# Second layer's self-attention: three value products stand behind the next scores on TensorE

## The chip, the cores and the metric

The kernel runs on one core of a Trainium2 chip. The metric is the device time of one execution in microseconds (us), median over several executions; lower is better. The engines of the core are TensorE (PE in the profile, with its weight loads as PEld), VectorE (DVE), ScalarE (ACT), GpSimd (POOL) and SyncE (SP), which issues most DMAs.

## The reference, cut to what matters

The program is a two-layer decoder trunk over 512 tokens of width 1024. Each layer is a token mixer, a cross-attention into 256 memory tokens and a gated feed-forward network, each behind a norm and with a residual add. The change lies in the mixer of the second layer: grouped-query attention over a causal band of 128 keys, 16 query heads of 64 on 2 key heads, with a learned sink per head in the denominator.

```
def swa_sink_mixer(h, cos, sin, w_qkv, b_qkv, sinks, w_out, b_out):
    proj = h @ w_qkv + b_qkv
    q, k, v = split(proj)                      # 16 query heads, 2 key and value heads, 64 wide
    q, k = partial_rope(q), partial_rope(k)
    s = (q . k) * hd ** -0.5, masked to 0 <= distance <= 127
    m = maximum(max(s), sink)
    e = exp(s - m)
    p = e / (sum(e) + exp(sink - m))
    return (p @ v) @ w_out + b_out
```

## The kernel before, in words

The order of the work is written out by hand for each engine as one straight list; the engines meet only at semaphores. Each engine takes its own list strictly in order, so an instruction that waits holds up all that stands behind it on that engine.

The attention works on 8 pairs of heads, `p` 0 to 7; head `n` is `2p + e`. The 512 tokens are 4 blocks of 128, cut into two chunks `c` (blocks 0 and 1, blocks 2 and 3). For each pair the steps are these.

- `window_scores(p, c)` on PE writes the scores of one chunk, both heads, into one PSUM bank per head. These two banks are the same for every pair and chunk, so it waits until `window_maxima` of the chunk before has read them (`s_max`).
- `window_maxima(p, c)` on DVE adds the mask, takes the maxima and copies the scores into SBUF. `window_exps(p, c)` on ACT makes the exponentials and their sums, `window_denominator(p)` on DVE the reciprocals, `normalise_window(p, e)` on POOL the product.
- `window_turns(p, e, c)` on PE transposes the blocks of one head and chunk (3 blocks in chunk 0, 4 in chunk 1) into one PSUM bank per chunk. It waits for the normalised head (`s_prob`) and until the turn before it in that bank has been copied out.
- `window_copied(p, e)` copies that bank to SBUF: DVE takes chunk 0, ACT takes chunk 1. There are three homes for these copies (`prob_t`, head `n` uses `n % 3`). So from head 3 on it first waits, in `s_head`, until the value product of pair `(n - 3) // 2` has been made: head 5, which is `window_copied(2, 1)`, waits for `window_values(1)`.
- `window_values(p)` on PE is the value product, 28 matmuls of both heads; it counts up `s_head`. `output(wn, p, p)` splits its result into a high part (ACT, writes `f_hi`, waits for `s_head`) and a low part (DVE, writes `f_lo`).

Between these PE does `keys_half(j, e)`, 12 matmuls of the memory keys that the next cross-attention needs, and later the output projection. DVE also makes low halves of weights (`w_lo`, line 1469), POOL their high halves (`w_hi`, line 709). The last two query tiles get their rotary part late: DVE rotates them (`rotate_pack(2)`), then ACT issues two DMAs (`spread(2)`, line 2559) that put them back, and `window_scores(6, 0)` waits for both.

The orders of the other engines around the change are: on DVE `window_copied(2, 0)`, `window_maxima(4, 0)`, `output` 0, `window_copied(2, 1)`, `window_denominator(3)`, `window_maxima(4, 1)`, `w_lo`, `output` 1, `window_copied(3, 0)`, `window_denominator(4)`, `window_maxima(5, 0)`, `rotate_pack(2)`, `window_copied(3, 1)`, `window_maxima(5, 1)`. On ACT `spread(2)`, `window_exps(5, 0)`, `output` 3, `window_exps(5, 1)`, `window_exps(6, 0)`, `window_copied(4, 0)`. On POOL `normalise_window(3, 0)`, `w_hi`, `normalise_window(3, 1)`, `normalise_window(4, 0)`.

Lines in the profile: 1270 is a score matmul, 1286 a turn, 1299 a value product, 1082, 1085 and 1086 are `keys_half`; 1916 is `window_maxima`, 1925 and 1926 `window_denominator`, 1934 and 2581 the copies on DVE and ACT, 2571 the exponentials, 698 the normalisation, 2366 and 1620 `output` on ACT and DVE.

Of the kernel before, what the change touches and what calls it, by code (L numbers as in the profile page):

```python
# [191 lines left out]
def trunk(nc, x, mem, w_in, w_gates, w_out0, w_qkv, w_out1, xa_wq, xa_wkv, xa_wo, w_gate_up, w_down,  # L192
          vectors, gains, mask0, mask1, rope_cos, rope_sin, identity, out):
    ctx = ExitStack()
    with ctx:
# [584 lines left out]
        def _(pe):  # L780
# [287 lines left out]
            def memory_keys(l, units, halves=(0, 1)):  # L1068

                a, u0 = (mx, UNIT0["mixer"] + Y_UNITS) if l == 0 else (wn, UNIT0["window"] + Q_UNITS)  # L1070
                for j in units:
                    pe.wait_ge(s_ml, DB * l + 2 * j + 2)
                    pe.wait_ge(s_lo, u0 + j + 1)
                    half = (u0 + j) % SLOTS
                    for m in [2 * e + i for e in halves for i in range(2)]:
                        o = ps[:, a["k_banks"][m // 2], (m % 2) * M:(m % 2 + 1) * M]
                        for kk in range(2):
                            k = 2 * j + kk
                            mh, ml = mem_hi[l][:, k, :], mem_lo[l][:, k, :]
                            whi, wlo = w_hi[:, half, kk, P * m:P * (m + 1)], w_lo[:, half, kk, P * m:P * (m + 1)]  # L1080

                            ins = pe.matmul(o, whi, mh, start=k == 0 and m % 2 == 0, stop=False, skip_group_check=True)
                            if m == 0 and kk == 0:
                                ins.then_inc(s_used, 1)
                            pe.matmul(o, whi, ml, start=False, stop=False, skip_group_check=True)
                            ins = pe.matmul(o, wlo, mh, start=False, stop=k == DB - 1, skip_group_check=True)
                        if j == 3 and m % 2:
                            ins.then_inc(a["s_filler"], 1)
# [151 lines left out]
            for l in (0, 1):  # L1240
                if l:
# [17 lines left out]
                    def window_scores(p, c):  # L1259
                        if c == 0:  # L1260
                            pack_ = 0 if p < 3 else 1 if p < 6 else 2
                            pe.wait_ge(s_spread[pack_], SPREAD1[pack_])
                        x_ = 2 * p + c
                        if x_:
                            pe.wait_ge(wn["s_max"], 2 * x_)
                        for i in wn["chunks"][c]:
                            c0 = wn["start"][i] - wn["base"][c]
                            for e in range(2):
                                r = slice(HD * e, HD * e + HD)
                                ins = pe.matmul(ps[:, wn["s_banks"][e], c0:c0 + wn["wide"][i]],  # L1270
                                                q1[r, p, i * P:(i + 1) * P],
                                                k1[r, p // 4, P * wn["first"][i]:P * (i + 1)], start=True, stop=True)
                                if i == wn["chunks"][c][-1]:
                                    ins.then_inc(wn["s_scores"], 1)

                    def window_turns(p, e, c):
                        n = 2 * p + e
                        k = 2 * n + c
                        if k == 0:
                            pe.wait_ge(s_v1, 1)  # L1280
                        if c == 0:
                            pe.wait_ge(wn["s_prob"], n + 1)
                        if k >= 2:
                            pe.wait_ge((wn["s_pt_dve"], wn["s_pt_act"])[c], n)
                        for x_, (i, j, src) in enumerate(wn["blocks"][c]):
                            ins = pe.transpose(ps[:, wn["t_banks"][c], P * x_:P * (x_ + 1)], wn["prob"][n][:, src:src + P],  # L1286
                                               ident[:])
                        ins.then_inc(wn["s_turned"], 1)

                    def window_values(p):  # L1290
                        pe.wait_ge(wn["s_pt_dve"], 2 * p + 2)
                        pe.wait_ge(wn["s_pt_act"], 2 * p + 2)
                        if p >= 2:
                            pe.wait_ge(wn["s_o_lo"], p - 1)
                        blocks = [b for c in wn["blocks"] for b in c]
                        for x_, (i, j, src) in enumerate(blocks):
                            for e in range(2):
                                n = 2 * p + e
                                ins = pe.matmul(ps[HD * e:HD * e + HD, wn["o_banks"][p % 2], P * i:P * (i + 1)],  # L1299
                                                v1[:, j, HD * (p // 4):HD * (p // 4) + HD], wn["prob_t"][n][:, src:src + P],  # L1300
                                                start=x_ == 0, stop=x_ == len(blocks) - 1)
                        ins.then_inc(wn["s_head"], 1)
# [4 lines left out]
                    def keys_half(j, e):  # L1307
                        if j == 0:
                            pe.wait_ge(s_qkv1, 9 + e)
                        memory_keys(1, (j,), (e,))  # L1310
# [39 lines left out]
                    window_turns(2, 0, 0)  # L1350
                    window_scores(4, 0)
                    window_turns(2, 0, 1)
                    window_values(1)
                    window_turns(2, 1, 0)
                    window_scores(4, 1)
                    window_turns(2, 1, 1)
                    keys_half(1, 1)
                    window_values(2)
                    window_turns(3, 0, 0)
                    window_scores(5, 0)  # L1360
                    window_turns(3, 0, 1)
                    window_turns(3, 1, 0)
                    keys_half(2, 0)
                    window_turns(3, 1, 1)
                    window_scores(5, 1)
                    keys_half(2, 1)
                    window_values(3)
                    window_turns(4, 0, 0)
                    window_turns(4, 0, 1)
                    window_scores(6, 0)  # L1370
                    keys_half(3, 0)
                    window_turns(4, 1, 0)
                    window_scores(6, 1)
# [1495 lines left out]
```

## Time and profile before

| what | value |
|---|---|
| time, median of 3 runs | 1294.56 us (1294.43 to 1294.66) |
| time of the profiled execution | 1293.95 us |
| its span | 1292.2 us |
| PE busy | 1285.0 us, 99% |
| PE weight loads busy | 1115.3 us, 86% |
| DVE busy | 916.1 us, 71% |
| ACT busy | 537.4 us, 42% |
| POOL busy | 251.6 us, 19% |

The span runs from the first to the last instruction of the program. PE is busy in nearly all of it, the other engines in part. The shares are means over stages of different make; the attention of the second layer is the stretch from about 751 to 834 us.

### The profile page before, as it was taken

Reading aid. Unit: us, or ns where it says so; the run is one execution under the profiler, and the core shown is the slowest. Engines: PE = TensorE matmul, PEld = TensorE weight load, DVE = VectorE, ACT = ScalarE, POOL = GpSimd, SP = SyncE. Lnnn points to the kernel's source line nnn. Section 1 sums busy time; section 2 is a strip of 40 time slices with the busy share of each in tenths; the row PEclk is TensorE's granted clock in tenths of the full one; section 3 lists DMA queues with packets and bytes.
Section 4 is the critical chain, followed back from the end, with each engine's and each line's share of the span. In section 5 each row is a group of like instructions: output and inputs, shape, how many; then the busy total and the mean of one; then the engine's idle time right before and its main releaser. Section 6 shows DMA issues by size and latency. Waiting matters only on the chain.

```text
span 1292.2 us, 19977 instructions
## 1 busy us (share of the span) xinstructions
PE 1285.0 (99%) x7548; PEld 1115.3 (86%) x7548; DVE 916.1 (71%) x1461; ACT 537.4 (42%) x1130; POOL 251.6 (19%) x290
## 2 busy tenths in 40 slices
PE   9999999999999999999999999999999999999998
PEld 8888778888888998899988878888888998899986
DVE  7988856346689984388955778557789983489842
ACT  6347455124533560055612347425433650166512
POOL 0222254212322002100021226423321002000020
PEclk9999999999999999999999999999999999999999
DMA  7334322232433423333323341133333333333232
GB/s 249 102 95 114 92 71 92 82 98 82 129 89 97 126 83 98 98 115 100 104 92 114 106 118 57 50 98 98 99 98 98 115 98 92 98 122 99 83 98 98
DMA packets 96846, 130.73 MB, mean 101 GB/s; under 512 B 5329, under 2 KB 62161, under 8 KB 96753
## 3 DMA queue, kind: packets, MB, share of 16 engines
q1 hardware_dynamic: 94976, 127.29, 32.1%
q10 hardware_dynamic: 1776, 2.18, 0.6%
q8 instruction: 60, 0.98, 0.3%
q14 instruction: 34, 0.27, 0.1%
HBM read 124.67 MB, written 2.10 MB: 98 GB/s over the span
## 4 chain that ended last, share of the span: by engine, by line
PE 97%; issue 1%; DVE 1%; DMA 0%; POOL 0%; ACT 0%; SPq 0%; DVEq 0%; POOLq 0%; ACTq 0%
PE ps L787 18%; PE ps L791 18%; PE ps L790 18%; PE ps L956 8%; PE ps L955 8%; PE ps L954 8%; PE ps L1441 1%; PE ps L1440 1%; PE ps L1437 1%; PE ps L1270 1%; PE ps L1286 1%; PE ps L1299 1%; PE ps L1159 1%; PE ps L839 1%; PE ps L847 1%
## 5 line engine op out<-in xcount | busy, mean ns | idle before, releaser
L709 POOL TENSOR_SCALAR w_hi<-raw 128x1024 fp32r<-128x1024 f32 x156 | 178.7, 1146 | 938.9 <-PE ps L956 366.8
L1469 DVE TENSOR_TENSOR w_lo<-raw,w_hi 128x1024 fp32r<-128x1024 f32 x161 | 204.1, 1273 | 181.9 <-POOL w_hi L709 178.4
L787 PE MATMUL ps<-f_hi,w_hi 128*128 128x512 f32 x720 | 281.0, 390 | 0.2 <-DVEq L1865 0.2
L791 PE MATMUL ps<-f_hi,w_lo 128*128 128x512 f32 x720 | 280.2, 389 | 0.0
L790 PE MATMUL ps<-f_lo,w_hi 128*128 128x512 f32 x720 | 280.2, 389 | 0.0
L955 PE MATMUL ps<-zq_lo,quad_hi 128*128 128x256 f32 x896 | 253.6, 283 | 0.0
L954 PE MATMUL ps<-zq_hi,quad_hi 128*128 128x256 f32 x896 | 253.5, 283 | 0.0
L955 PEld LDWEIGHTS ps<-zq_lo,quad_hi 128*128 128x128 f32 x896 | 172.0, 192 | 0.2
L954 PEld LDWEIGHTS ps<-zq_hi,quad_hi 128*128 128x128 f32 x896 | 172.0, 192 | 0.2
L787 PEld LDWEIGHTS ps<-f_hi,w_hi 128*128 128x128 f32 x720 | 135.2, 188 | 28.6 <-DVEq L1865 0.4
L791 PEld LDWEIGHTS ps<-f_hi,w_lo 128*128 128x128 f32 x720 | 135.2, 188 | 28.3
L790 PEld LDWEIGHTS ps<-f_lo,w_hi 128*128 128x128 f32 x720 | 135.2, 188 | 27.7
L956 PE MATMUL ps<-zq_hi,quad_v_lo 128*128 128x256 f32 x512 | 144.9, 283 | 0.0
L787 PE MATMUL ps<-z_hi,w_hi 128*128 128x512 f32 x304 | 120.5, 397 | 0.0
L791 PE MATMUL ps<-z_hi,w_lo 128*128 128x512 f32 x304 | 118.5, 390 | 0.0
L790 PE MATMUL ps<-z_lo,w_hi 128*128 128x512 f32 x304 | 118.4, 389 | 0.0
L956 PE MATMUL ps<-zq_hi,quad_raw_lo 128*128 128x256 f32 x384 | 108.7, 283 | 0.0
L2689 ACT ACTIVATE quad_hi<-quad_raw 128x512 fp32r<-128x512 f32 x96 | 57.3, 621 | 113.9 <-DMA quad_raw<-in_w_gate_up 113.0
L956 PEld LDWEIGHTS ps<-zq_hi,quad_v_lo 128*128 128x128 f32 x512 | 98.3, 192 | 0.0
L2108 DVE TENSOR_TENSOR quad_v_lo<-quad_v,quad_hi 128x512 fp32r<-128x512 f32 x128 | 87.8, 688 | 3.0 <-ACT quad_hi L2689 3.0
L2108 DVE TENSOR_TENSOR quad_raw_lo<-quad_raw,quad_hi 128x512 fp32r<-128x512 f32 x96 | 63.9, 686 | 24.2 <-ACT quad_hi L2689 24.0
L2689 ACT ACTIVATE quad_hi<-quad_v 128x512 fp32r<-128x512 f32 x128 | 74.1, 623 | 13.5 <-DVE quad_v L2103 13.4
(270 smaller groups left out, 2042.8 us busy)
## 6 DMA issues: line engine op xcount, KB each, us to landing
quad_raw<-in_w_gate_up SPq DMA_DIRECT2D x64, 512.0 KB
raw<-in_w_down SPq DMA_DIRECT2D x44, 512.0 KB
raw<-in_w_gate_up SPq DMA_DIRECT2D x48, 256.0 KB
raw<-in_w_out SPq DMA_DIRECT2D x20, 512.0 KB
raw<-in_w_in SPq DMA_DIRECT2D x19, 512.0 KB
raw<-in_xa_wkv SPq DMA_DIRECT2D x16, 512.0 KB
raw<-in_w_in SPq DMA_DIRECT2D x17, 256.0 KB
raw<-in_xa_wq SPq DMA_DIRECT2D x8, 512.0 KB
```

What stands on the lines that cost most here:

```text
L709: pool.tensor_scalar(w_hi[:, slot], raw[:, slot], 1.0, 1.0, ALU.mult, ALU.mult).then_inc(s_hi, 1)
L787: ins = pe.matmul(o, whi, rhi, start=start, stop=False)
L790: pe.matmul(o, whi, rlo, start=False, stop=False)
L791: return pe.matmul(o, wlo, rhi, start=False, stop=stop)
L839: ins = pe.matmul(ps[:, m, :], w_hi[:, j, kk, P * m:P * (m + 1)], zh, start=k == 0, stop=False)
L847: pe.matmul(ps[:, m, :], w_lo[:, j, kk, P * m:P * (m + 1)], zh, start=False, stop=False)
L954: pe.matmul(o, whi, zh, start=start and k == 0, stop=False, skip_group_check=True)
L955: pe.matmul(o, whi, zl, start=False, stop=False, skip_group_check=True)
L956: ins = pe.matmul(o, wlo, zh, start=False, stop=k == 3, skip_group_check=True)
L1469: dve.tensor_tensor(w_lo[:, slot], raw[:, slot], w_hi[:, slot].bitcast(F32), ALU.subtract).then_inc(s_lo, 1)
L2108: dve.tensor_tensor(kind_lo(q, i), kind_full(q, i), kind_hi(i).bitcast(F32), ALU.subtract).then_inc(s_wl, 1)
L2689: act.activation(kind_hi(i), kind_full(q, i), ACT.Copy).then_inc(s_wh, 1)
```

## The change

Three calls on PE's list are moved: `window_values(1)` from ahead of two turns to behind `window_scores(4, 1)`, `window_values(2)` from ahead of `window_turns(3, 0, 0)` to behind `window_scores(5, 0)`, and `window_values(3)` from ahead of `window_turns(4, 0, 0)` to behind `window_scores(6, 0)`. The lists of all other engines, every wait and every instruction stay as they are.

```
                     window_turns(2, 0, 0)
                     window_scores(4, 0)
                     window_turns(2, 0, 1)
-                    window_values(1)
                     window_turns(2, 1, 0)
                     window_scores(4, 1)
+                    window_values(1)
                     window_turns(2, 1, 1)
                     keys_half(1, 1)
-                    window_values(2)
                     window_turns(3, 0, 0)
                     window_scores(5, 0)
+                    window_values(2)
                     window_turns(3, 0, 1)
                     window_turns(3, 1, 0)
                     keys_half(2, 0)
                     window_turns(3, 1, 1)
                     window_scores(5, 1)
                     keys_half(2, 1)
-                    window_values(3)
                     window_turns(4, 0, 0)
                     window_turns(4, 0, 1)
                     window_scores(6, 0)
+                    window_values(3)
                     keys_half(3, 0)
```

On PE, at the first value product that moves, the list differs as follows (`+` stands in the changed kernel, `-` in the one before; `prob_window_170` is head 5, the turns of pair 2's second head, and the 128x256 matmuls are `window_scores(4, 1)`).

```order
 L1286 MATMUL ps<-ident,prob_window_169 128x128 x4
+L1286 MATMUL ps<-ident,prob_window_170 128x128 x3
+L1270 MATMUL ps<-k_82,q_62 128x256 x4
 L1299 MATMUL ps<-prob_t_window_183,v_92 64x128
...
 L1299 MATMUL ps<-prob_t_window_184,v_92 64x128
-L1286 MATMUL ps<-ident,prob_window_170 128x128 x3
-L1270 MATMUL ps<-k_82,q_62 128x256 x4
 L1286 MATMUL ps<-ident,prob_window_170 128x128 x4
```

The three turns and the scores of pair 4's second chunk now come first; the 28 matmuls of the value product follow.

On PE, at the third one that moves, ahead of and behind the value product of pair 3 (`prob_window_173` is the first head of pair 4, the 128x128 and 128x256 matmuls of line 1270 are `window_scores(6, 0)`).

```order
 L1086 MATMUL ps<-f_hi,w_lo 128x256
+L1286 MATMUL ps<-ident,prob_window_173 128x128 x7
+L1270 MATMUL ps<-k_82,q_62 128x128 x2
+L1270 MATMUL ps<-k_82,q_62 128x256 x2
 L1299 MATMUL ps<-prob_t_window_187,v_92 64x128
...
 L1299 MATMUL ps<-prob_t_window_188,v_92 64x128
-L1286 MATMUL ps<-ident,prob_window_173 128x128 x7
-L1270 MATMUL ps<-k_82,q_62 128x128 x2
-L1270 MATMUL ps<-k_82,q_62 128x256 x2
 L1082 MATMUL ps<-f_hi,w_hi 128x256
```

Here seven turns and the first scores of pair 6 move ahead of the value product, which is now followed by the memory keys.

## Rows read from the trace of the kernel before

**Rows 1.** The chain of waits, whole program: shares by engine.

```profile
PE 97%; issue 1%; DVE 1%; DMA 0%; POOL 0%; ACT 0%; SPq 0%; DVEq 0%; POOLq 0%; ACTq 0%
```

**Rows 2.** Window: PE, PEld, DVE, ACT, POOL busy us (instructions); PEclk, DMA share, GB/s.

```profile
790.00:800.00 10.00, 10.00 (x103) 8.48 (x103) 9.90 (x30) 5.13 (x17) 8.89 (x14) 1.00 0.22 63
```

**Rows 3.** Timeline of PE, first two places: start us, length us, what, count.

```profile
783.46 0.28 PE L1086 MATMUL ps<-f_hi,w_lo 128*128 128x256 f32 x1
783.58 0.49 PE L1286 MATMUL ps<-ident,prob_window 128*128 128x128 f32 x3
...
784.86 0.66 PE L1286 MATMUL ps<-ident,prob_window 128*128 128x128 f32 x4
785.45 1.75 PE L1299 MATMUL ps<-prob_t_window,v 128*64 128x128 f32 x28
787.12 0.55 PE L1286 MATMUL ps<-ident,prob_window 128*128 128x128 f32 x3
787.60 1.13 PE L1270 MATMUL ps<-k,q 64*128 64x256 f32 x8
...
789.08 0.36 PE L1082 MATMUL ps<-f_hi,w_hi 128*128 128x256 f32 x1
...
790.48 0.28 PE L1086 MATMUL ps<-f_hi,w_lo 128*128 128x256 f32 x1
790.68 1.75 PE L1299 MATMUL ps<-prob_t_window,v 128*64 128x128 f32 x28
```

**Rows 4.** Timeline of PE, third place and the turns that follow later.

```profile
799.19 1.75 PE L1299 MATMUL ps<-prob_t_window,v 128*64 128x128 f32 x28
800.87 0.98 PE L1286 MATMUL ps<-ident,prob_window 128*128 128x128 f32 x7
801.78 0.93 PE L1270 MATMUL ps<-k,q 64*128 64x128 f32 x8
...
807.20 0.93 PE L1286 MATMUL ps<-ident,prob_window 128*128 128x128 f32 x7
```

**Rows 5.** Timeline of DVE and PE where PE waits for a copy.

```profile
812.83 0.56 DVE L1934 COPY prob_t_window<-ps 128x384 f32<-128x384 f32 x1 [0.60 <-PE ps L1286]
...
813.53 1.04 PE L1286 MATMUL ps<-ident,prob_window 128*128 128x128 f32 x7 [0.30 <-DVE prob_t_window L1934]
```

**Rows 6.** Timeline of DVE, first place to third.

```profile
783.39 1.43 DVE L1469 TENSOR_TENSOR w_lo<-raw,w_hi 128x1024 fp32r<-128x1024 f32 x1
...
786.55 0.08 DVE L1916 DVE_READ_ACCUMULATOR2_ANT stat<- 128x1 f32 x1
...
787.71 0.56 DVE L1934 COPY prob_t_window<-ps 128x384 f32<-128x384 f32 x1 [0.47 <-PE ps L1286]
...
788.77 0.48 DVE L1916 CUSTOM_DVE_ANT_0 prob_window<-ps,m,neg_sinks 128x256 f32<-128x256 f32 x1 [0.19 <-PE ps L1270]
...
790.39 2.11 DVE L1469 TENSOR_TENSOR w_lo<-raw,w_hi 128x1024 fp32r<-128x1024 f32 x1
...
797.32 0.77 DVE L1567 TENSOR_TENSOR pack<-rope,rope 64x512 f32<-64x512 f32 x1
```

**Rows 7.** Timeline of POOL: pair 3's first head, weights, pair 3's second head.

```profile
788.67 1.74 POOL L698 TENSOR_SCALAR prob_window<-prob_window,stat 128x128 f32<-128x128 f32 x4 [3.51 <-DVE stat L1926]
790.38 1.04 POOL L709 TENSOR_SCALAR w_hi<-raw 128x1024 fp32r<-128x1024 f32 x1
791.40 2.69 POOL L698 TENSOR_SCALAR prob_window<-prob_window,stat 128x128 f32<-128x128 f32 x4
```

**Rows 8.** ACT's second DMA of `spread(2)`, and the landing of such DMAs.

```profile
798.67 0.61 ACTq L2559 DMA_DIRECT2D q<-pack  x1
DMA to landing us min/median/max: 2.0/2.0/2.0
```

**Rows 9.** Timeline of ACT: `output` 3 and `window_copied(4, 0)`.

```profile
801.09 0.58 ACT L2366 ACTIVATE f_hi<-ps 128x512 fp32r<-128x512 f32 x1
...
805.66 0.59 ACT L2581 ACTIVATE prob_t_window<-ps 128x512 f32<-128x512 f32 x1
```

More of the change, by code:

```diff
@@ L1352, in _ @@
                     window_turns(2, 0, 1)
-                    window_values(1)
                     window_turns(2, 1, 0)
                     window_scores(4, 1)
+                    window_values(1)
                     window_turns(2, 1, 1)
                     keys_half(1, 1)
-                    window_values(2)
                     window_turns(3, 0, 0)
                     window_scores(5, 0)
+                    window_values(2)
                     window_turns(3, 0, 1)
@@ L1366, in _ @@
                     keys_half(2, 1)
-                    window_values(3)
                     window_turns(4, 0, 0)
@@ L1370, in _ @@
                     window_scores(6, 0)
+                    window_values(3)
                     keys_half(3, 0)
```

## The prediction

> **What bounds the kernel now.** I read the chain of waits first: the chain that ended last lies on PE with 97% of the span [rows 1]. So time is gained or lost only where PE idles or where its blocks get longer or shorter. Next the windows: in 790 to 800 us, in the middle of the change, PE is busy throughout at a granted clock of 1.00, and DVE is busy for 9.90 of 10 us [rows 2]. DVE therefore cannot catch up there: whatever makes it late stays late until about 800 us. Last the timelines of all five engines around the three places, because the question is which semaphore each moved block meets at its new place. All sums below are on the profiled execution (1293.95 us, 1.75 us outside its span); the median of the runs lies 0.61 us above it, and I add the difference to the median.
>
> **What the change saves: switches on PE.** No instruction is added or removed, only the kinds of matmul that follow each other. From start to start, four turns before a value product take 785.45 - 784.86 = 0.59 us and three turns behind one, before scores, 787.60 - 787.12 = 0.48 us [rows 3]. At the first place these seven now stand together between two blocks of scores. Seven turns behind a value product and before scores take 801.78 - 800.87 = 0.91 us [rows 4]; I take this for them, so 0.59 + 0.48 - 0.91 = 0.16 us goes. At the other two places the value product no longer follows memory keys: from the last key matmul to a value product are 790.68 - 790.48 = 0.20 us, to a turn 783.58 - 783.46 = 0.12 us [rows 3]; and seven turns behind keys, 0.93 us long at 807.20 us, take 0.86 instead of 0.91 us if the next block begins 0.07 us before their end, as at 801.78 us [rows 4]. That is 0.13 us each. What follows the value product now (turns, and at the third place keys) has no row of its own; I take it as after scores. Sum 0.42 us, between 0.3 and 0.55 us.
>
> **First place, the scores' banks.** `window_scores(4, 1)` writes the two banks that `window_maxima(4, 0)` must have read. The last of these ended at 786.55 + 0.08 = 786.63 us [rows 6]. Before, the value product stood in between and the scores started at 787.60 us, with 1 us to spare. Now they would start at 784.86 + 0.91 = 785.77 us. What a semaphore costs shows at 813.53 us: PE starts 0.14 us after the copy that it waited for had ended at 812.83 + 0.56 = 813.39 us [rows 5]. So the scores start at 786.77 us and PE idles for 1.00 us (0.9 to 1.05, with 0.04 to 0.19 us for the semaphore). The scores with four turns take 789.08 - 787.60 = 1.48 us, the value product 787.12 - 785.45 = 1.67 us [rows 3], so the keys start at 786.77 + 1.48 + 1.67 = 789.92 us instead of 789.08: PE is 0.84 us late.
>
> **Second place, through DVE and POOL.** The moved value product has a second client. `window_copied(2, 1)` on DVE copies head 5 into the home of head 2 and so waits for `window_values(1)`. Before, that ended at 785.45 + 1.75 = 787.20 us [rows 3], and the copy ran at 787.71 us when its turns were done [rows 6]. Now the value product starts one block of scores (1.13 us less 0.07) after 786.77, at 787.83, and ends at 789.58 us; the copy starts at 789.60, 1.89 us later. Behind it on DVE stand `window_denominator(3)` and `window_maxima(4, 1)`. POOL's `normalise_window(3, 0)` started 0.96 us behind the copy and took 1.74 us [rows 7], so it now ends at 792.30 us, and `window_turns(3, 0, 0)` can start at 792.44 us. PE reaches them after the keys, which take 790.48 + 0.12 - 789.08 = 1.52 us: at 791.44 us. It idles for 1.00 us (0.9 to 1.1). Before, POOL was done at 790.41 us and the turns came at 790.68 + 1.67 = 792.35 us, behind the value product.
>
> `window_turns(3, 1, 0)` needs `normalise_window(3, 1)`, which ended 794.09 - 790.41 = 3.68 us behind the first head, a `w_hi` and some stretching in between [rows 7]; now 792.30 + 3.68 = 795.98, and with 0.14 us 796.1 us. PE gets there at 792.44 + 0.42 (three turns) + 0.86 (scores) + 1.67 (values) + 0.49 (four turns) = 795.88 us. It idles for 0.2 us (0 to 0.4). PE is then 0.84 + 1.00 - 0.13 + 0.2 = 1.91 us late.
>
> That stretching is one place where a rule and the trace meet. DVE's `w_lo` takes 1.43 us alone and 2.11 us where it begins at 790.39 us beside POOL's `w_hi` of 790.38 to 791.42 us, and POOL's next four instructions then take 2.69 instead of 1.74 us [rows 6, 7]. The Trainium skill says the same (SBUF — State Buffer, section Who interferes with whom): a DVE instruction with two SBUF inputs and a GpSimd instruction that reads SBUF block each other, and the order of issue decides who waits. By that rule the order may turn here, as `w_lo` would be ready 0.3 us before `w_hi`: POOL would end at 796.1 us, and DVE be some 0.6 us earlier than taken below. The sum would be 0.2 us less.
>
> **Third place, a DMA and ACT.** `window_scores(6, 0)` waits for the two DMAs of `spread(2)`, which ACT issues when DVE's rotation is done. That ended at 797.32 + 0.77 = 798.09 us [rows 6]. The only idle time of DVE behind the copy of head 5 was about 0.2 us before 788.77 us, waiting for the scores [rows 6]; it falls away, and with some 0.1 us lost between instructions 1.6 us of the 1.89 us remain: 799.7 us. The second DMA was issued 0.58 us behind the rotation and landed 2.0 us after that [rows 8]: now at 802.3 us, and the scores may start at 802.44 us. PE gets there at 799.19 - 0.08 + 1.91 + 0.86 = 801.88 us [rows 4]. It idles for 0.56 us (0 to 1.2). Before, the landing at 800.67 us met scores at 801.78 us, behind the value product.
>
> The value product of pair 3 then starts at 802.44 + 0.86 = 803.30 and ends at 805.05 us; before, 799.19 + 1.75 = 800.94 us [rows 4]. ACT's `output` 3 waits for it and holds up four blocks on ACT: it moves from 801.09 to 805.2 us, and `window_copied(4, 0)`, which ended at 805.66 + 0.59 = 806.25 us with ACT busy in between [rows 9], now ends at 810.36 us. `window_turns(4, 1, 1)` writes the bank that it reads: from 810.50 us. PE gets there at 807.20 + 1.91 - 0.13 + 0.56 = 809.54 us. It idles for 0.96 us (0.8 to 1.0: the third wait, if it falls away, moves both sides alike).
>
> **Sum.** 1.00 + 1.00 + 0.2 + 0.56 + 0.96 - 0.42 = 3.3 us. Later stages hang on PE, and the wait of 813.53 us [rows 5] is a turn, its copy and the next turn in one bank, so it moves with PE and gives nothing back. The profiled execution would take 1293.95 + 3.3 = 1297.25 us, the median 1294.56 + 3.3 = 1297.9 us. With all low ends (0.9 + 0.9 + 0 + 0 + 0.8 - 0.55) it is 2.05 us, with all high ends (1.05 + 1.1 + 0.4 + 1.2 + 1.0 - 0.3) 4.45 us: 1296.6 to 1299.0 us.
>
> **Rivals.**
> - *Not slower: the switches win.* The scores of pair 4 start 0.8 us earlier than before, so their maxima and exponentials come earlier, and PE could meet ready operands everywhere. Then only the 0.42 us of switches count: 1294.1 us. It decides where the wait for the maxima is below 0.4 us. Against it: maxima that end at 786.63 us for scores ready at 785.77 us.
> - *The first wait only, or the first and second place.* If DVE, ACT and the DMA have more slack than I read, the waits behind the first fall away: 0.84 - 0.26 = 0.6 us, 1295.2 us; with the second place 1.91 - 0.13 = 1.8 us, 1296.3 us. For it: the terms 0.2 and 0.56 are differences of long sums. Against it: DVE is full [rows 2], and each engine keeps its order.
> - *The late ACT reaches further.* `window_exps(5, 1)` stands behind `output` 3 too; DVE's `window_denominator(5)`, the maxima behind it and POOL's pair 5 then come within 0.4 to 0.7 us of PE's need. If one is missed by as much, 4 us and more: 1298.6 to 1299.4 us.
> - *The clock.* Were the idle times to bring the granted clock down to 1.2 GHz for some 5 us, the same work would take twice as long: 5 us more, 1303 us. The trace has 1.00 around such a wait already, and none here is over 1.1 us.
>
> **Chances.** The forecast 0.61, the few-waits case 0.20, not slower 0.06, further 0.10, the clock 0.03. About 0.2%, 2.6 us, is what a measurement of this kernel can tell from no change, so slower begins at 1297.15 us. About a tenth of the forecast's share lies under that: slower 0.54 + 0.13 = 0.67, within 0.2% 0.07 + 0.20 + 0.03 = 0.30, faster 0.03. The range reaches into the few-waits case and the further one: 1296.0 to 1299.2 us; the forecast's own is 1296.6 to 1299.0 us.
>
> **What the profile after would show.** PE idle about 1.0 us before `window_scores(4, 1)`, released by line 1916; 1.0 us before `window_turns(3, 0, 0)`, released by POOL's line 698, with DVE's copy of head 5 waiting for line 1299; then 0.2 us; 0.6 us before `window_scores(6, 0)`, released by a DMA; 1.0 us before `window_turns(4, 1, 1)`, released by ACT's copy, with `output` 3 waiting for PE. PE's waits would be some 3.7 us more in total and nothing would differ after 835 us but the shift. Blocks of turns and scores with their old lengths and no idle before them would prove me wrong at that place; a shift that grows or shrinks after 815 us would overturn the last step.

## The result, and the profile after

The changed kernel takes 1296.99 us (median of 17 runs, 1296.45 to 1297.34), the kernel before 1294.22 us (17 runs, 1293.78 to 1294.67): 2.8 us more, ratio 1.0021 with a 95% interval of 1.0014 to 1.0027. So it is slower, clear of the noise, and by very little: 0.2%. The forecast was 1297.9 us, with 1294.56 us for before; as a difference, 3.3 us against 2.8 measured. The prediction called a growth of 2.6 us, about 0.2%, the least that counts as slower; 2.8 us is just above that, though the time itself is below the 1297.15 us that it worked out from 1294.56 us.

The loss is idle time of PE in one stretch. Windows of the span, PE busy first, of the kernel before and then of the changed one (columns as in [rows 2]):

```profile
0.00:780.00 780.00, 778.38 (x4379) 667.34 (x4379) 559.90 (x879) 327.19 (x654) 157.93 (x172) 1.00 0.35 106
780.00:820.00 40.00, 39.70 (x378) 32.51 (x375) 32.41 (x111) 30.32 (x110) 22.74 (x43) 1.00 0.17 52
```

```profile
0.00:780.00 780.00, 778.40 (x4367) 667.51 (x4369) 558.93 (x876) 326.57 (x652) 157.66 (x172) 1.00 0.35 106
780.00:820.00 40.00, 37.46 (x375) 30.39 (x372) 31.46 (x112) 28.22 (x101) 22.52 (x42) 1.00 0.15 44
```

Up to 780 us PE is busy for the same time in both. In 780 to 820 us it is busy for 39.70 - 37.46 = 2.24 us less, at a clock of 1.00 in both. PE's waits, in total, times and longest, name who released it:

```profile
PE ps L1286 <- POOL prob_window L698: 0.9, 1, 0.9
PE ps L1270 <- DVE stat L1916: 0.7, 1, 0.7
PE ps L1286 <- ACT prob_t_window L2581: 0.6, 1, 0.6
PE ps L1286 <- DVE prob_t_window L1934: 0.3, 1, 0.3
```

These are the rows that lie in the stretch. The first three are new. The last was there before [rows 5].

**A ruler.** Single executions differ by up to 0.9 us before this stretch even begins: its first turn (`window_turns(2, 0, 0)`) starts at 783.58 us before, 784.23 us in the changed kernel, and between 783.46 and 784.35 us in the kernels below. So I measure the stretch from that turn to the first matmul of `window_values(5)` instead. It is 814.50 - 783.58 = 30.92 us before, in one trace, as there is one trace of each kernel. PE's timeline of the changed kernel, at all places (start us, length us, what, count, idle before and who ended it):

```profile
784.23 0.49 PE L1286 MATMUL ps<-ident,prob_window 128*128 128x128 f32 x3
...
785.51 1.09 PE L1286 MATMUL ps<-ident,prob_window 128*128 128x128 f32 x7
787.34 1.13 PE L1270 MATMUL ps<-k,q 64*128 64x256 f32 x8 [0.74 <-DVE stat L1916]
788.40 1.75 PE L1299 MATMUL ps<-prob_t_window,v 128*64 128x128 f32 x28
790.08 0.65 PE L1286 MATMUL ps<-ident,prob_window 128*128 128x128 f32 x4
...
793.01 0.55 PE L1286 MATMUL ps<-ident,prob_window 128*128 128x128 f32 x3 [0.86 <-POOL prob_window L698]
...
796.03 1.22 PE L1286 MATMUL ps<-ident,prob_window 128*128 128x128 f32 x7
...
801.65 0.93 PE L1286 MATMUL ps<-ident,prob_window 128*128 128x128 f32 x7
802.52 0.93 PE L1270 MATMUL ps<-k,q 64*128 64x128 f32 x8
...
810.40 0.98 PE L1286 MATMUL ps<-ident,prob_window 128*128 128x128 f32 x7 [0.63 <-ACT prob_t_window L2581]
...
817.75 1.75 PE L1299 MATMUL ps<-prob_t_window,v 128*64 128x128 f32 x28
```

The stretch is 817.75 - 784.23 = 33.52 us, 2.60 us longer. The brackets count idle time from the modelled end of the matmul before; counted from start to start, as the prediction did, a wait is some 0.1 to 0.2 us longer. The seven turns of 785.51 us take 1.83 us to the scores where 0.91 us is their own time: 0.92 us. The turns of 793.01 us come 1.0 us late, as the keys ahead of them end at 792.0 us. The seven turns of 796.03 us take 0.97 us to the keys behind them, where they took 0.75 us before: 0.2 us. The scores of 802.52 us follow their turns after 0.87 us: no wait. The turns of 810.40 us come 0.79 us late, as the keys ahead of them end at 809.61 us, and take 0.05 us longer than behind keys: 0.84 us.

On DVE the last instruction of `window_maxima(4, 0)`, then on DVE and POOL the copy of head 5 and what hangs on it:

```profile
787.20 0.08 DVE L1916 DVE_READ_ACCUMULATOR2_ANT stat<- 128x1 f32 x1
...
790.26 0.56 DVE L1934 COPY prob_t_window<-ps 128x384 f32<-128x384 f32 x1 [2.38 <-PE ps L1299]
...
792.62 1.41 DVE L1469 TENSOR_TENSOR w_lo<-raw,w_hi 128x1024 fp32r<-128x1024 f32 x1
...
799.07 0.77 DVE L1567 TENSOR_TENSOR pack<-rope,rope 64x512 f32<-64x512 f32 x1
```

```profile
791.23 1.73 POOL L698 TENSOR_SCALAR prob_window<-prob_window,stat 128x128 f32<-128x128 f32 x4 [5.42 <-DVE stat L1926]
792.93 2.01 POOL L709 TENSOR_SCALAR w_hi<-raw 128x1024 fp32r<-128x1024 f32 x1
```

DVE idles for 2.38 us, released by the value product (line 1299), where before it waited 0.47 us for the turns [rows 6]. POOL's pair 3 starts 2.56 us later than in [rows 7], 1.9 us later when the trace's own offset of 0.65 us is taken off. And `w_lo` and `w_hi` have changed parts: `w_lo` takes 1.41 us where it took 2.11 us, `w_hi` 2.01 us where it took 1.04 us.

On ACT, `output` 3 waits for the value product of pair 3, and the copy that the last wait is for comes late:

```profile
805.17 0.60 ACT L2366 ACTIVATE f_hi<-ps 128x512 fp32r<-128x512 f32 x1 [2.23 <-PE ps L1299]
...
809.76 0.58 ACT L2581 ACTIVATE prob_t_window<-ps 128x512 f32<-128x512 f32 x1
```

### The profile page after: what moved, and what is told of

It reads as the page before. It is cut to its first block, busy times and chain, and to the rows that moved or that the text cites. A ratio compares the mean times of both kernels' runs of the same rounds, so it can differ in the third digit from the quotient of the medians.

```text
span 1295.5 us, 19977 instructions
## 1 busy us (share of the span) xinstructions
PE 1286.1 (99%) x7548; PEld 1116.0 (86%) x7548; DVE 914.8 (71%) x1461; ACT 537.6 (41%) x1130; POOL 251.7 (19%) x290
## 4 chain that ended last, share of the span: by engine, by line
PE 96%; issue 1%; ACT 1%; POOL 1%; DVE 0%; DMA 0%; SPq 0%; ACTq 0%; DVEq 0%; POOLq 0%
PE ps L787 18%; PE ps L790 18%; PE ps L791 18%; PE ps L956 8%; PE ps L955 8%; PE ps L954 8%; PE ps L1440 1%; PE ps L1441 1%; PE ps L1437 1%; PE ps L1286 1%; PE ps L1299 1%; PE ps L1270 1%; PE ps L1159 1%; PE ps L839 1%; PE ps L1101 1%
## 5 line engine op out<-in xcount | busy, mean ns | idle before, releaser
L1469 DVE TENSOR_TENSOR w_lo<-raw,w_hi 128x1024 fp32r<-128x1024 f32 x161 | 203.7, 1270 | 181.0 <-POOL w_hi L709 177.3
```

What stands on the lines that cost most here:

```text
L1469: dve.tensor_tensor(w_lo[:, slot], raw[:, slot], w_hi[:, slot].bitcast(F32), ALU.subtract).then_inc(s_lo, 1)
```

## The experiments

The theory is the prediction's chain: three semaphores that the moved blocks now meet too early (the scores' banks, the home of head 5's copy, the bank of the turns behind ACT's list). Its main rival says that a value product behind scores costs by itself, some 0.9 us at each of the three places, whatever else hangs on it. Each kernel was timed beside the kernel before on the same chip. The interval of one ratio is 0.0009 either way, about 1.2 us, so times alone tell only the larger differences apart; the stretch is the finer measure.

| kernel | stretch, us | against 30.92 | median time against before |
|---|---|---|---|
| all three moves | 33.52 | +2.60 | +2.77 |
| first move only | 32.86 | +1.94 | +2.16 |
| second move only | 30.92 | 0.00 | +0.36 |
| third move only | 32.79 | +1.87 | +1.53 |
| all, own home for head 5 | 32.42 | +1.50 | +1.38 |
| all, output 3 later on ACT | 32.71 | +1.79 | +1.63 |
| all, both | 31.60 | +0.68 | +0.77 |
| all, `w_lo` later on DVE | 33.94 | +3.02 | +2.92 |
| another order | 30.66 | -0.26 | -0.19 |

The two last columns agree within 0.4 us in every row: within that, what happens in the stretch is what the program gains or loses.

### One move at a time

The first move alone:

```
                     window_turns(2, 0, 1)
-                    window_values(1)
                     window_turns(2, 1, 0)
                     window_scores(4, 1)
+                    window_values(1)
                     window_turns(2, 1, 1)
                     keys_half(1, 1)
                     window_values(2)
```

> Only window_values(1) is moved, the other two stand as before. Measure: the stretch on PE from the first turn of window_turns(2, 0, 0) to the first matmul of window_values(5), 30.92 us before and 33.52 us with all three moves. Chain theory (scores' banks, then the home of head 5, then POOL): 0.9 us idle before window_scores(4, 1), no idle before window_turns(3, 0, 0), as window_values(2) stands ahead of them, but about 1.1 us before window_turns(3, 1, 0), since POOL is as late as with all three; stretch 32.8 to 32.9 us, time +1.9 us. Rival (the first wait is the only cost of this move and the second belongs to the second move): stretch 31.7 us, time +0.8 us.

Measured: 1296.38 us, ratio 1.0016 (1.0007 to 1.0025), stretch 32.86 us. PE's timeline, pair 3:

```profile
793.91 0.55 PE L1286 MATMUL ps<-ident,prob_window 128*128 128x128 f32 x3
794.38 0.93 PE L1270 MATMUL ps<-k,q 64*128 64x128 f32 x8
795.24 0.66 PE L1286 MATMUL ps<-ident,prob_window 128*128 128x128 f32 x4
796.86 0.55 PE L1286 MATMUL ps<-ident,prob_window 128*128 128x128 f32 x3 [0.96 <-POOL prob_window L698]
```

The first head's turns (793.91 us) wait for nothing, since `window_values(2)` stands ahead of them, and the second head's turns wait 1.1 us from start to start, for POOL. The move costs 1.9 us by itself: 0.9 us for the banks and 1.1 us for POOL, less 0.16 us of switches. POOL is late whether or not the second product has moved. The rival had 31.7 us.

The second move alone:

```
                     keys_half(1, 1)
-                    window_values(2)
                     window_turns(3, 0, 0)
                     window_scores(5, 0)
+                    window_values(2)
                     window_turns(3, 0, 1)
```

> Only window_values(2) is moved. Chain theory: nothing is waited for at window_turns(3, 0, 0), because POOL is on time; the switches save about 0.15 us, which window_turns(3, 1, 0) waits away for POOL: stretch 30.9 us (30.8 to 31.0), time within 0.2 us of before. Rival (a value product behind scores costs by itself some 0.9 us, as in each of the three places): stretch 31.7 us, time +0.8 us.

Measured: 1294.58 us, ratio 1.0001 (0.9992 to 1.0010), stretch 30.92 us, the same as before. There is no new row in PE's waits; only this block has become longer:

```profile
794.17 1.16 PE L1286 MATMUL ps<-ident,prob_window 128*128 128x128 f32 x7
```

The seven turns take 0.92 us to the keys behind them (795.09 - 794.17), where they took 0.75 us before, which is about what the switches had saved. Here a value product stands behind scores and costs nothing on balance, far from 0.9 us, so the rival falls. This is also the step that the sum of all three had hidden: the 1.0 us of idle time found at the second place belongs to the first move.

The third move alone:

```
                     keys_half(2, 1)
-                    window_values(3)
                     window_turns(4, 0, 0)
                     window_turns(4, 0, 1)
                     window_scores(6, 0)
+                    window_values(3)
```

> Only window_values(3) is moved. Chain theory: DVE is on time, the DMA lands at about 1.0 us before PE's scores would start less the 1.7 us by which they come earlier, so 0.7 to 0.85 us idle before window_scores(6, 0), released by the DMA; then 0.85 us before window_turns(4, 1, 1), released by ACT's copy; less 0.15 us of switches: stretch 32.3 to 32.5 us, time +1.5 us. Rival (the third place cost what the sum of all three shows for it, 0.01 and 0.84 us): no wait for the DMA, stretch 31.6 us, time +0.7 us.

Measured: 1295.75 us, ratio 1.0012 (1.0003 to 1.0021), stretch 32.79 us, 0.3 us over the expected range. PE's timeline, and DVE's with the rotation:

```profile
798.96 0.95 PE L1286 MATMUL ps<-ident,prob_window 128*128 128x128 f32 x7
801.02 0.93 PE L1270 MATMUL ps<-k,q 64*128 64x128 f32 x8 [1.10 <-DMA q<-pack]
```

```profile
796.51 0.96 DVE L1566 TENSOR_TENSOR rope<-rope,sin_t 64x512 f32<-64x512 f32 x1
797.50 0.85 DVE L1567 TENSOR_TENSOR pack<-rope,rope 64x512 f32<-64x512 f32 x1
```

The wait for the DMA is 1.2 us from start to start (without it the scores would start at 798.96 + 0.86 = 799.82 us, and they start at 801.02), where 0.7 to 0.85 us were expected. The rotation is what I had too short: its last two instructions took 0.96 and 0.85 us here, 0.67 and 0.77 us in the trace of before, which is 0.37 us of the difference. What makes them longer is not shown; POOL's normalisations run beside them in both traces, and the kernel with another order, at the end of this part, leaves DVE's list alone too and again has 0.96 and 0.85 us. The other half, ACT, is as expected, and the direction too: the third move is dear by itself (1.9 us) and cheaper in company (0.7 us more than the first move alone), because PE is late by then.

### Taking the causes away with all three moves in place

Head 5's two copies write a free piece of memory, so nothing makes them wait for `window_values(1)`:

```
-        wn["prob_t"] = [at(..., homes[n % 3]) for n in range(C_HEADS)]
+        wn["prob_t"] = [at(..., z_mk if n == 5 else homes[n % 3]) for n in range(C_HEADS)]
...
-                        if n >= 3:
+                        if n >= 3 and n != 5:
                             dve.wait_ge(wn["s_head"], (n - 3) // 2 + 1)
```

(The same condition is changed in ACT's `window_copied`.)

> All three moves, and head 5's transposed probabilities get a home of their own, so that its two copies no longer wait for window_values(1). Chain theory: DVE's copy of head 5 runs as soon as its turns are done, POOL is on time, the idle 1.0 us before window_turns(3, 0, 0) and the 0.2 us before window_turns(3, 1, 0) go; 0.9 us before window_scores(4, 1) stays, 0.3 us or so before window_scores(6, 0) comes, 0.85 us before window_turns(4, 1, 1) stays: stretch 32.4 to 32.7 us, time +1.7 us against before. Rival (POOL or DVE are late for want of time, the home plays no part): stretch 33.5 us, time +2.8 us.

Measured: 1295.60 us, ratio 1.0010 (1.0001 to 1.0019), stretch 32.42 us. PE and POOL:

```profile
787.32 1.13 PE L1270 MATMUL ps<-k,q 64*128 64x256 f32 x8 [0.74 <-DVE stat L1916]
788.39 1.75 PE L1299 MATMUL ps<-prob_t_window,v 128*64 128x128 f32 x28
790.07 0.66 PE L1286 MATMUL ps<-ident,prob_window 128*128 128x128 f32 x4
...
791.99 0.49 PE L1286 MATMUL ps<-ident,prob_window 128*128 128x128 f32 x3
...
800.33 0.93 PE L1286 MATMUL ps<-ident,prob_window 128*128 128x128 f32 x7
801.40 0.93 PE L1270 MATMUL ps<-k,q 64*128 64x128 f32 x8
```

```profile
788.74 1.74 POOL L698 TENSOR_SCALAR prob_window<-prob_window,stat 128x128 f32<-128x128 f32 x4 [2.95 <-DVE stat L1926]
```

POOL starts pair 3 at 788.74 instead of 791.23 us, and the turns of 791.99 us follow the keys at once. The wait for the banks stays as it was, 0.74 us in the row. That shows the path of the second wait: value product, home of head 5, DVE, POOL, PE. The 1.2 us of waits go. Some 0.2 us turn up again before `window_scores(6, 0)`, since PE is there earlier (1.07 us from the turns of 800.33 us to the scores, 0.86 us of own time; with both repairs, below, the same wait has the DMA as its releaser). The switches that the wait had spoiled give the rest of the 1.10 us gained.

On ACT, `output` 3 goes behind the copy that the turns wait for:

```
                     window_exps(5, 0)
-                    output(wn, 3, 3)
                     window_exps(5, 1)
                     window_exps(6, 0)
                     window_copied(4, 0)
+                    output(wn, 3, 3)
```

> All three moves, and on ACT output 3 is moved behind window_copied(4, 0), so that the exponentials of pairs 5 and 6 and the copy no longer stand behind the wait for window_values(3). Measure: the stretch on PE from the first turn of window_turns(2, 0, 0) to the first matmul of window_values(5), 30.92 us before, 33.52 us with all three moves. Theory (ACT's list carries the third place's cost): the 0.84 us idle before window_turns(4, 1, 1) goes, stretch 32.7 us, time +2.0 us against before. Rival (DVE's or POOL's lateness stands right behind ACT's, so that another wait takes its place): stretch 33.2 us or more, time +2.5 us.

Measured: 1295.81 us, ratio 1.0013 (1.0004 to 1.0022), stretch 32.71 us, as expected. ACT's timeline:

```profile
807.11 0.57 ACT L2581 ACTIVATE prob_t_window<-ps 128x512 f32<-128x512 f32 x1
807.58 0.58 ACT L2366 ACTIVATE f_hi<-ps 128x512 fp32r<-128x512 f32 x1
```

The copy is done at 807.68 us, 2.1 us before its turns start in this kernel, at 809.76 us; with the three moves alone it ended at 809.76 + 0.58 = 810.34 us, 0.06 us before its turns. The wait for ACT is gone from PE's list, and none takes its place.

Both together:

> All three moves, head 5's copies in a home of their own, and output 3 behind window_copied(4, 0) on ACT. Theory: the two causes add up; left are 0.9 us before window_scores(4, 1) and 0.2 us before window_scores(6, 0), less 0.4 us of switches: stretch 31.6 us (32.42 us with the home alone, less 0.84 us), time +0.8 us against before. Rival (the causes share a slack): stretch 32.0 us or more.

Measured: 1294.95 us, ratio 1.0005 (0.9996 to 1.0014), stretch 31.60 us, within 0.01 us what the two gains give together. PE's timeline before `window_scores(6, 0)`:

```profile
799.75 0.93 PE L1286 MATMUL ps<-ident,prob_window 128*128 128x128 f32 x7
800.83 0.93 PE L1270 MATMUL ps<-k,q 64*128 64x128 f32 x8 [0.16 <-DMA q<-pack]
```

Left are the banks' wait of 0.9 us and 0.2 us for the DMA, less the switches. So 1.1 and 0.8 us of the loss go away without touching PE's list, by one home and by one place in ACT's list. The banks' wait was not taken away by a run of its own; it rests on its releaser in the trace and on its size, 0.74 us in the bracket of every kernel that has the first move.

### The step that failed: who is first, `w_lo` or `w_hi`

With all three moves in place, on DVE `low_to`, which makes `w_lo`, goes behind `output` 1, so that POOL's `w_hi` has begun when it starts:

```
                     window_maxima(4, 1)
-                    low_to(wn_unit + 8)
                     output(wn, 1, 1)
+                    low_to(wn_unit + 8)
                     window_copied(3, 0)
```

> All three moves, and on DVE the w_lo of 792.62 us is moved behind output 1, so that it starts when POOL's w_hi already runs. Theory (who starts first holds the other up; the third wait of the prediction failed to come because w_lo started 0.3 us ahead of w_hi): w_lo takes 2.0 to 2.1 us instead of 1.41, DVE's rotation ends 0.6 us later, and 0.4 to 0.6 us of idle time appear before window_scores(6, 0), released by the DMA, while the wait before window_turns(3, 1, 0) falls from 0.24 to 0.2 us or less; stretch 33.9 to 34.1 us, time +3.2 us against before. Rival (the wait failed to come because the DMA was faster or PE later than reckoned): w_lo 1.4 us, no wait for the DMA, stretch 33.5 us.

Measured: 1297.10 us, ratio 1.0023 (1.0014 to 1.0032), stretch 33.94 us. DVE, POOL and PE:

```profile
793.03 1.83 DVE L1469 TENSOR_TENSOR w_lo<-raw,w_hi 128x1024 fp32r<-128x1024 f32 x1
...
799.36 0.68 DVE L1567 TENSOR_TENSOR pack<-rope,rope 64x512 f32<-64x512 f32 x1
```

```profile
792.75 1.05 POOL L709 TENSOR_SCALAR w_hi<-raw 128x1024 fp32r<-128x1024 f32 x1
```

```profile
802.72 0.93 PE L1270 MATMUL ps<-k,q 64*128 64x128 f32 x8 [0.31 <-DMA q<-pack]
```

With `w_hi` first, at 792.75 us, `w_hi` takes its 1.05 us and `w_lo` is held up (1.83 us; I had expected 2.0 to 2.1, but it begins 0.28 us behind `w_hi` and not with it). The rotation's end (line 1567) moves with it, from 799.84 - 784.23 = 15.61 to 800.04 - 784.01 = 16.03 us behind the start of the stretch. The wait for the DMA before `window_scores(6, 0)` appears, 0.38 us from start to start, and the stretch is 0.42 us longer. The third wait of the prediction is real, then, and whether it comes depends on which of two instructions starts first. Its size here is below the 0.4 to 0.6 us expected, as `w_lo` is.

### Another order of the same kind

Against the kernel before, `window_values(1)` goes one block earlier, `window_values(2)` stays, and `window_values(3)` goes between the turns of pair 4 and the scores of pair 6:

```
                     window_scores(4, 0)
+                    window_values(1)
                     window_turns(2, 0, 1)
-                    window_values(1)
...
                     keys_half(2, 1)
-                    window_values(3)
                     window_turns(4, 0, 0)
                     window_turns(4, 0, 1)
+                    window_values(3)
                     window_scores(6, 0)
```

> Another order of the same kind without its waits: window_values(1) directly behind window_scores(4, 0), that is ahead of where it stood, window_values(2) as before, window_values(3) behind window_turns(4, 0, 1) and ahead of window_scores(6, 0). Theory (a value product is free where it stands between two uses of the scores' banks and before its DVE client is late; only switches between kinds of matmul count): no new wait, 0.15 us saved at the first place and 0.1 us at the third: stretch 30.65 to 30.75 us, time 0.2 us less than before, within its noise. Rival (any value product behind other blocks costs): stretch 31.2 us or more.

Measured: 1293.99 us, ratio 0.9998 (0.9989 to 1.0007), stretch 30.66 us. PE's waits are those of before. The stretch is 0.26 us shorter, what the switches were expected to save at the two places, and since no block meets a semaphore early, all of it is kept. In the time it can't be told from no change; in the trace it is the shortest stretch of all.

## Why the prediction was right, and where it was wrong

Right in direction and mechanism, and in four of the five waits; one wait failed to come. Step by step, each from start to start:

- *Switches.* Reckoned 0.42 us. The first place gives 0.16 us, with 0.91 us of own time again taken for the seven turns (0.59 + 0.48 before). At the second, what a turn gains by standing behind keys is lost when it has to be waited for: the three turns of 793.01 us take 0.48 us to the scores, as behind a value product. That leaves some 0.36 us. The blocks for which the prediction had no row (turns and keys behind a value product) take the same as behind scores, within 0.01 us.
- *The scores' banks.* Reckoned 1.00 us, measured 0.92 us, within 0.02 us the same with all three moves, with the first alone and with the free home. The semaphore costs less than the 0.14 us taken from [rows 5]: the scores start 0.06 us after line 1916's last instruction ended at 787.20 + 0.08 = 787.28 us.
- *The home of head 5, DVE and POOL.* Reckoned 1.00 and 0.2 us, measured 1.0 and 0.2 us. The free home took both away. What the prediction put badly is the heading: it ascribed the wait to the second place, and the second move costs nothing. It is the first move's second cost.
- *The DMA.* Reckoned 0.56 us, measured 0.01 us. This is the step that failed. It took `w_lo` at 2.11 us for the main sum and left the other order to a sentence of its own. In the changed kernel `w_lo` started at 792.62 us, 0.31 us ahead of `w_hi`, and took 1.41 us; DVE gained 0.7 us, lost 0.16 us again in the rotation (its first product took 0.91 instead of 0.75 us), and so was 1.1 us late at the end of it instead of 1.6 us. The DMA landed just as PE arrived: the weight load of the scores still waited 0.18 us for it, the matmuls did not. That it came to nothing, and not to 0.1 or 0.2 us, is chance. The Trainium skill's rule (SBUF — State Buffer, section Who interferes with whom), that the order of issue decides who is held up, agrees with both traces: each time the one that starts first keeps its own time (1.04 and 1.41 us) and the other is about 0.7 to 1.0 us longer. It isn't held for the whole of the first: in the kernel before, `w_lo` ended at 790.39 + 2.11 = 792.50 us, 0.35 us before 791.42 + 1.43 us. The prediction saw that the order might turn, and had the 0.3 us right, but gave the turn only 0.2 us. Its own numbers give 0.4 us: DVE 0.6 us earlier closes the whole 0.56 us, and POOL's end at 796.1 us, with 0.14 us for the semaphore, against PE at 795.88 us makes the wait ahead of it 0.36 instead of 0.2 us. That would have been a forecast of 2.9 us.
- *ACT.* Reckoned 0.96 us, measured 0.84 us. The cause is shown by the one move on ACT's list, which took 0.81 us away.
- *Sum.* 0.92 + 1.0 + 0.2 + 0 + 0.84 - 0.36 = 2.6 us, the measured growth of the stretch. Of the 0.7 us by which 3.3 was too much, 0.56 us are the DMA. The result still lies in the range because the range let this wait be 0.
- *Rivals.* The granted clock stays at 1.00 in the whole stretch. After the stretch the shift neither grows nor shrinks by more than 0.04 us up to the last matmuls: the wait for the copy is there as before, and nothing is given back. Of the rival of few waits, one part came true, the DMA's slack; the second place and ACT came as reckoned.

## What to carry to other kernels

A block that seems to do nothing but fill time between two others may be what keeps a semaphore from being seen: before it is moved, list what it releases (here a home for a copy, and a place in ACT's list) and what the blocks behind it will now meet earlier. A move's cost can show at a place where another move was made, so single moves have to be run to say which of them is dear. With every engine in strict order, the cheap repair may lie in another engine's list: one line on ACT was worth 0.8 us, more than all switches that the change could save.

## What the runs showed that I had not expected

Two instructions of 1.0 and 1.4 us on POOL and DVE, 0.3 us apart, decided 0.4 us on PE ten microseconds later, by way of a rotation and a DMA: with `w_lo` first there was no wait, with `w_hi` first one of 0.38 us. A block of matmuls that waits for nothing is repeated to 0.01 us from place to place and kernel to kernel (a value product of 28 takes 1.67 to 1.69 us to whatever follows, in all ten kernels), while the ten traces differ by 0.9 us before the stretch begins. For a change of this size, the stretch in the trace is the better ruler than the time. It is no exact one: an instruction of DVE's rotation took 0.67 us in one kernel and 0.96 us in another with the same DVE list, and that reaches PE where a DMA is the last to come.
